# Reordered sums, table load, turns and cache loads around two stage boundaries of a two-layer decoder trunk

**Trace summary.** One profiled execution on the slowest core, in us unless ns is written; L12 is line 12 of the kernel. 1 busy time (PEld: TensorE's weight loads), 2 busy tenths in 40 slices (PEclk: granted clock), 3 DMA queues, 4 the chain that ended last, 5 costly groups with the idle time before them and its releaser, 6 DMA issues.

```text
span 1265.5 us, 26824 instructions
## 1 busy us (share of the span) xinstructions
PE 1219.1 (96%) x9921; PEld 1183.5 (94%) x9921; DVE 886.9 (70%) x1412; ACT 691.9 (55%) x1101; POOL 237.7 (19%) x333
## 2 busy tenths in 40 slices
PE   5999999789999999999999999999999999999998
PEld 5999999779799889999999999999998899999998
DVE  5676646888888876776744978788468648677448
ACT  5454435575666646555545764565365546444345
POOL 3000002112222110122244333332014301000001
PEclk8999999899999999999999989999999899999999
DMA  8555554634444445858687666766742135555552
GB/s 313 187 182 179 183 174 158 237 118 175 138 138 159 150 132 192 304 196 282 226 306 240 220 221 206 259 198 223 252 166 85 59 129 174 183 180 182 183 181 86
DMA packets 61280, 239.08 MB, mean 189 GB/s; under 512 B 7064, under 2 KB 8256, under 8 KB 56704
## 3 DMA queue, kind: packets, MB, share of 16 engines
q1 hardware_dynamic: 54864, 197.01, 46.5%
q0 software_dynamic: 6064, 40.66, 9.1%
q10 hardware_dynamic: 288, 0.54, 0.1%
HBM read 226.87 MB, written 13.39 MB: 190 GB/s over the span
## 4 chain that ended last, share of the span: by engine, by line
PE 80%; DVE 12%; ACT 4%; issue 3%; POOL 1%; DMA 0%; DVEq 0%; SPq 0%; ACTq 0%; POOLq 0%
PE bank L432 25%; PE bank L433 24%; PE bank L434 24%; DVE wlo L1373 3%; DVE xact L1617 1%; ACT whi L974 1%; DVE xl L1392 1%; PE bank L573 1%; POOL sq L1977 1%; DVE x L1403 1%; PE bank L773 1%; PE bank L768 1%; ACT L1158 1%; PE bank L464 1%; DVE sq L1723 0%
## 5 line engine op out<-in xcount | busy, mean ns | idle before, releaser
L1373 DVE TENSOR_TENSOR wlo<-raw,whi 128x1024 fp32r<-128x1024 f32 x369 | 458.5, 1246 | 260.0 <-ACT whi L974 259.0
L432 PE MATMUL bank<-xh,whi 128*128 128x264 f32 x2024 | 586.3, 290 | 16.6 <-DVE xl L1392 13.1
L433 PE MATMUL bank<-xl,whi 128*128 128x264 f32 x2024 | 578.0, 286 | 0.0
L434 PE MATMUL bank<-xh,wlo 128*128 128x264 f32 x2024 | 577.3, 285 | 0.0
L974 ACT ACTIVATE whi<-raw 128x1024 fp32r<-128x1024 f32 x369 | 387.6, 1055 | 277.0 <-PE bank L434 263.7
L432 PEld LDWEIGHTS bank<-xh,whi 128*128 128x128 f32 x2024 | 386.0, 191 | 22.7 <-issue 14.8
L433 PEld LDWEIGHTS bank<-xl,whi 128*128 128x128 f32 x2024 | 386.2, 191 | 1.0
L434 PEld LDWEIGHTS bank<-xh,wlo 128*128 128x128 f32 x2024 | 384.0, 190 | 0.0
L432 PE MATMUL bank<-hh,whi 128*128 (+1 forms) x896 | 255.8, 286 | 1.7 <-DVE xact L1488 0.9
L434 PE MATMUL bank<-hh,wlo 128*128 (+1 forms) x896 | 255.1, 285 | 0.0
L433 PE MATMUL bank<-hl,whi 128*128 (+1 forms) x896 | 254.4, 284 | 0.0
(11 more groups left out here) (311 smaller groups left out, 1010.3 us busy)
## 6 DMA issues: line engine op xcount, KB each, us to landing
raw<-weights SPq DMA_DIRECT2D x369, 512.0 KB, 3.5
under<-ssm POOLq DMA_DIRECT2D x8, 1024.0 KB, 5.3
xact<-ssm POOLq DMA_DIRECT2D x8, 1024.0 KB, 7.3
out_ssm_s<-xact POOLq DMA_DIRECT2D x8, 1024.0 KB, 5.0
xact<-dtx_rows POOLq DMA_DIRECT2D x5, 1024.0 KB, 10.2
zs<-dtx_rows POOLq DMA_DIRECT2D x2, 1024.0 KB, 13.4
x<-xT SPq DMA_DIRECT2D x1, 1056.0 KB, 5.8
xact<-stat_rows POOLq DMA_DIRECT2D x2, 528.0 KB, 7.0
```

The lines of the kernel that those rows point to most:

```text
L432: pe.matmul(out, whi[:, w, c], rh, start=start, stop=False)
L433: pe.matmul(out, whi[:, w, c], rl, start=False, stop=False)
L434: return pe.matmul(out, wlo[:, w, c], rh, start=False, stop=stop)
L1373: dve.tensor_tensor(wlo[:, s, :], raw[:, s, :], whi[:, s, :].bitcast(F32), ALU.subtract).then_inc(lo_ready, 1)
```

**Old kernel.**

| what | value |
| --- | --- |
| time, median of 3 runs | 1267.29 us (1263.3 to 1267.35) |
| the profiled execution's own time | 1267.29 us |
| its span in the profile | 1265.5 us |
| PE busy | 1219.1 us (96%) |
| DVE busy | 886.9 us (70%) |
| ACT busy | 691.9 us (55%) |
| POOL busy | 237.7 us (19%) |
| chain that ended last | PE 80%, DVE 12%, ACT 4%, issue 3%, POOL 1% |
| granted TensorE clock, mean | 0.987 |

**Computes.**

```python
# layer 0 (mamba2_mixer) and layer 1 (window_attention over a shared K/V)
x = x + 0.5 * swiglu(rmsnorm(x, ffn1_norm[i]), ffn1_wi[i], ffn1_wo[i])
h = rmsnorm(x, mix_norm[i])
if i == 0:
    out, h_last, c_last = mamba2_mixer(h, ...)
else:
    q = rope(rmsnorm((h @ w_q).reshape(...), q_norm), pos)
    out = window_attention(q, k_all, v_all, hist_valid, sinks) @ w_o
x = x + out
x = x + 0.5 * swiglu(rmsnorm(x, ffn2_norm[i]), ffn2_wi[i], ffn2_wo[i])
gate = sigmoid(rmsnorm(x, ple_norm[i]) @ ple_gate[i])
x = x + gate * (p[i] @ ple_proj[i])
if i == 0:   # one K/V for every later layer, joined to the caches of the 8 sequences
    k_new, v_new = shared_kv(x, kv_norm, w_kv, k_norm, pos)
```

**Patch.** Five reorderings, with no work added or taken away:

- TensorE, start of f1i1: the sum over partitions of the squares comes after the third unit instead of after the first two.
- ScalarE, end of pg0: the load of the square-root table comes after the last sigmoid instead of after the last tile's split.
- GpSimd: the adds of the squares for f1i1 come after the issue of the load `late_b(5)` instead of before it; the load of the K cache is issued as soon as the background work has ended, that of the V cache when the K cache has landed, instead of both at set units of f1o1.
- TensorE, start of q: both first head turns come after four tiles of the third query unit; before, the first came after five and the second after all eight.
- ScalarE and VectorE, q: the split of the embedding input (`split_p`, `low_p`) and VectorE's `ahead("q", 0, 1)` come before the loop over pairs instead of inside it.

```diff
                 unit_pair(stage, b_wait, stage != "f1i1", rh, rl)
-                if stage == "f1i1":
-                    sums(stage)
                 for j in (2, 3):
                     unit_a(stage, 0, j, b_wait, rh=rh, rl=rl)
+                    if j == 2 and stage == "f1i1":
+                        sums(stage)
...
             unit_pair("q", 3)
             key_turn()
-            query_unit(2, range(5))
+            query_unit(2, range(4))
             turn(0)
-            query_unit(2, range(5, KT))
             turn(1)
+            query_unit(2, range(4, KT))
...
                         act.activation(gu[:, j % 4, :], gu[:, j % 4, :], ACT.Sigmoid).then_inc(sig_done, 1)
+                    if j == KT - 1 and gain is not None:
+                        act.preload_act_table(ACT.Sqrt)
                     if gain is not None and j >= 2:
...
                         split_tile(j - 2, gain, xh2)
-                if gain is not None:
-                    act.preload_act_table(ACT.Sqrt)
...
             ahead("q", 0, 1)
+            split_p(1)
             for s_ in range(3, PAIRS):
-                if s_ == 4:
-                    split_p(1)
                 ahead("q", 0, s_ - 1)
...
             ahead("q", 0, 0)
+            ahead("q", 0, 1)
+            low_p(1)
             for s_ in range(3, PAIRS):
                 maxima(s_ - 3)
-                if s_ == 3:
-                    ahead("q", 0, 1)
-                if s_ == 5:
-                    low_p(1)
...
                 pool.dma_start(late_a[q % 2], ssm0[q]).then_inc(late_a_in[q % 2], 16)
                 if q == 5:
                     pool.wait_ge(unit_used, U0["pg0"] + RING)
-                    add_squares("f1i1")
                 pool.dma_start(late_b(q), dtx_rows[q:q + 1, :].to_broadcast([P, SEQS * 256])).then_inc(late_b_in[q % 2], 16)
...
             late_load(5)
+            add_squares("f1i1")
...
+            pool.dma_start(kc, kcT).then_inc(cache_in, 16)
             link(pool, pool_step, steps, pool.memset(minus_half, -0.5))
...
-            pool.wait_ge(unit_used, U0["f1o1"] + 4 + RING)
-            pool.dma_start(kc, kcT).then_inc(cache_in, 16)
-            pool.wait_ge(unit_used, U0["f1o1"] + 12 + RING)
+            pool.wait_ge(cache_in, 16)
             pool.dma_start(vc, vc_in).then_inc(cache_in, 16)
```

**Predicted.** The prediction took TensorE, 96% busy, to bound the kernel, so only its gaps at two boundaries counted. Its terms, 1.7 + 0.5 - 0.5, gave about 1.7 us slower: 1268.8 us, range 1264 to 1273.

**Effect.** New time over old: 1.0076, so slower.

| what | before | after |
| --- | --- | --- |
| time, median of 5 runs | 1266.87 us (1263.3 to 1267.35) | 1274.11 us (1272.82 to 1276.08) |
| ratio after / before, 95% interval | | 1.0076 [1.0055, 1.0095] |
| the profiled execution's own time | 1267.29 us | 1281.47 us |
| its span | 1265.5 us | 1279.4 us |

The kernel became 0.76% slower, some 9.6 us. The two medians in the table are 7.24 us apart; the ratio rests on more runs of the changed kernel and lies near that of the means, 1275.52 us over 28 runs against 1265.75 us over the five of before. Timed again it was 0.97% slower [0.74, 1.21]. The profiled execution is 7 us longer than the median, so its rows show where time goes, and the sizes are taken from the timed runs.

A forecast was written before the change was run, and what follows sets the result against it.

The forecast's parts named there:

- its three terms: 1.7 us for a new stall in f1i1, 0.5 us more wait in q, 0.5 us returned in f1i1 by spreading DMA.
- The sums in f1i1: Start of f1i1: the chain shifts about 3.4 us past 1.85 us of slack, a new TensorE stall of about 1.7 us.
- The half clock feared behind the wait: f1i1: the new stall also drops the clock to half, some 2.6 us more; clearly slower had chance 0.22.
- The loads: Earlier loads take no visible wait off TensorE; spreading DMA may return some 0.5 us in f1i1.
- The order in q: Start of q: low parts before the first maxima and the second turn's wait for VectorE cost about 0.5 us more.
- The square-root table: Start of f1i1: ScalarE already idled 3.54 us waiting for the sums, so an earlier table load gains nothing.

**Why the prediction was wrong.**

The prediction put the change at 1.7 us slower, most likely within 0.3% of before, in 1264 to 1273 us. It was 0.76% slower (some 9.6 us, median 1274.11 us), and 0.97% in a second timing. The direction of its sum was right; its size and its range were wrong. One of its three terms had the wrong sign, and the other two were too small.

**The main cause.** No single reordering made the loss: four of them each make TensorE wait where it did not wait before, or longer. Put alone into the kernel before, they cost about the same: the sums of f1i1 (the first product stage of layer 1) after the third weight unit, with the earlier square-root table, 0.22%; the 1 MB load late_b(5) moved up into pg0, the stage ahead of f1i1, 0.19%; the loads of the K and V caches moved up, the K load from f1o1 to the last units of f1i1, ahead of the stage kv, 0.21%; the new order in q, the attention stage, 0.29%. They add to 0.91%, against 0.76 and 0.97% for the whole. TensorE's idle time adds in the same way: 1.3 to 3.1 us more for each alone, 8.0 us together, and 8.9 and 7.0 us more in two profiles of the whole change. With all loads put back into their old places the changed kernel, timed on the chip of the second timing, was 0.35% slower than before instead of 0.97%.

**The sums in f1i1: right mechanism, term a little too small.** The prediction let the chain root, rounding, low part slide by 3.4 us past a slack of 1.85 us, for a wait of 1.7 us at the fifth unit. Measured were 2.34 us, in the whole change and with this part alone, which was 0.22% (2.8 us) slower. The slide of the root was about right: with this part alone it stood 35.47 us after pg0's root, before 32.28 us, so 3.2 us later. The miss was on VectorE: the two low parts took 3.16 us there, not the 2.35 us of before. In their new place they run beside a GpSimd product of the state update, which before came after them; in the same trace another low part beside such a product took 1.95 us and one without it 1.21 us. That the product is the reason was not tested by moving it. The half clock feared behind the wait did not come: with this part alone the clock read 1.00 there.

**The loads: the step that failed.** The prediction said that the earlier loads take no visible wait off TensorE, and counted some 0.5 us gained in f1i1 by spreading the transfers. That looked only at the places that they left, not at those that they went to. In pg0 the new load runs beside another of 1 MB and beside the weight units: those landed in 8.0 us instead of 4.4 us, ScalarE waited 3.87 us for one, and TensorE then waited for its low part (2.46 us with this load alone). In kv ScalarE waited 2.56 us for a weight unit with the cache loads alone, 4.66 us in the profile of the whole. The term is 0.19% + 0.21%, some 5 us lost, where half a microsecond was to be gained. The 0.19% of late_b(5) is the least sure: its median alone was 0.44 us above that of before, and three of its seven runs were some 3 us longer than the others.

**The order in q: right mechanism, term too small.** The prediction saw that the second low part and `low_p` come ahead of the first maxima on VectorE, and that the second head turn waits for VectorE's answer to the first, but took only about 0.5 us for both, as VectorE has the same work to do. Its order is the order in which TensorE is fed: those two instructions (1.40 us and 0.70 us in the trace after) make the maxima and so the exponentials later, the second scores wait 2.41 us instead of 1.0 us, and the second turn waits 0.92 us. TensorE's idle time grew by 2.1 us with this part alone. In its profiled execution TensorE then ran 7.5 us at a mean clock of 0.58, between its two levels of 2.4 and 1.2 GHz, with 35 matmuls instead of the 64 with only the turns moved. Together 0.29%, some 3.7 us; moving only the two turns cost 0.04%, not told apart from nothing. The prediction had named a half clock as its way to be clearly slower, but at f1i1's new wait, not here.

**The square-root table.** The prediction gave its earlier load no worth. ScalarE waited 7.45 us for the sums after it, so the load ends nobody's wait there; it was not run by itself.

**What stays open.** Much the same waits went with different clocks, and no run shows why the clock falls in some executions and not in others. With all loads put back, TensorE had the 2.41 us wait in q and the clock stayed at 1.00; with only the cache loads put back, so with late_b(5) still early, the wait was 2.2 us and the clock behind it 0.58. Each against before on its own chip, the first of these was 0.35% slower and the second 0.93%, yet their profiles have the same 52.2 us of TensorE's idle time: the 8.1 us between them are the same 9921 matmuls in 1222.6 us instead of 1214.5 us. So beside the sums and the order of q the early late_b(5) shows as slower matmuls, 5.81 us of the difference in q, and not as more idle time. What the cache loads cost inside the whole change is not resolved either: without them it was 0.93% slower [0.74, 1.12], with them 0.76% [0.55, 0.95] and 0.97% [0.74, 1.21].

**What to carry to other kernels.**

A load that is moved is priced where it arrives: look at the DMA share and the landing time of the weight units in that stretch, and at how far ahead the ring is there, not at whether the load had a wait where it stood. Work moved ahead on an engine that feeds TensorE costs TensorE what stands behind it, even when the engine's total is the same; follow the next value that TensorE waits for through that engine's order. Where TensorE is 96% busy, several moves that look harmless can be several new waits: price each alone. Here their idle times added; their times added only roughly, as the clock differed between kernels and between executions. So compare TensorE's busy and idle time apart: idle time shows the waits, and busy time for the same matmuls shows the clock.

**What the runs showed of the hardware that was not expected.**

A wait of 2.41 us of TensorE was followed by 7.5 us at a mean clock of 0.58 in one kernel (the new order in q alone) and at 1.00 in another (the changed kernel with all loads put back), with the same wait at the same instruction. A 512 KB weight unit landed in 8.0 us instead of 4.4 us beside two loads of 1 MB, which landed in 5.0 and 9.5 us. VectorE's low part of 128x1024 took 1.95 us where a GpSimd product of 128x512 had started 0.17 us before it, and 1.21 us where none ran beside it; the two at the start of f1i1 took 3.16 us with such a product and 2.35 us without.
